# Expert hidden transpose moved from VectorE to TensorE and ScalarE, interleaved first-product columns, and three weight splits moved to GpSimd

**Profile.** The page is one execution under the profiler, slowest core; times in us unless marked ns, Lnnn a source line. Parts: engine busy times, 40 slices in busy tenths (PEclk is TensorE's granted clock), DMA queues, the critical chain, the costliest instruction groups (busy, mean ns, idle before and its releaser), DMA issues.

```text
span 1784.8 us, 30691 instructions
## 1 busy us (share of the span) xinstructions
PE 1377.0 (77%) x13324; PEld 1049.9 (59%) x13324; DVE 603.5 (34%) x865; ACT 435.5 (24%) x577; POOL 107.5 (6%) x29
## 2 busy tenths in 40 slices
PE   3999999889876766766657999988886755765765
PEld 3989999888733333334325999978843422422433
DVE  5758655644111001101004686566420100101002
ACT  5444544443200000000003545444210000000001
POOL 3501101024200000000000010010000000000000
PEclk7999999998988888888886999999888888887887
DMA  9463366434599999999998424662269999999994
GB/s 337 174 210 119 102 226 239 142 126 156 202 426 427 427 428 426 427 427 420 427 428 318 166 95 150 250 238 95 95 249 428 427 426 427 426 427 427 426 427 175
DMA packets 91939, 534.15 MB, mean 299 GB/s; under 512 B 9347, under 2 KB 12699, under 8 KB 65565
## 3 DMA queue, kind: packets, MB, share of 16 engines
q1 hardware_dynamic: 83592, 519.14, 72.2%
q10 hardware_dynamic: 8212, 13.00, 2.1%
HBM read 525.83 MB, written 6.29 MB: 298 GB/s over the span
## 4 chain that ended last, share of the span: by engine, by line
PE 43%; DMA 37%; issue 8%; DVE 8%; ACT 2%; ACTq 0%; POOL 0%; POOLq 0%; SPq 0%; DVEq 0%
DMA ring<-in_w_expert_out 34%; PE banks L1254 21%; PE banks L1558 5%; PE banks L1281 5%; PE banks L1532 3%; PE banks L1517 2%; DMA ring<-in_w_in 2%; PE banks L1569 2%; DMA ring<-in_w_expert_in 2%; DVE m_lo L814 1%; DVE hT L801 1%; DVE arena L1125 1%; PE banks L1415 1%; ACT w_hi L484 1%; DVE stat L798 1%
## 5 line engine op out<-in xcount | busy, mean ns | idle before, releaser
L1517 PE MATMUL banks<-ring,arena 128*32 128x256 f32 x4160 | 296.9, 436 | 147.5 <-DMA ring<-in_w_expert_in 142.5
L1517 PEld LDWEIGHTS banks<-ring,arena 128*32 128x32 f32 x4160 | 137.2, 122 | 288.2 <-DMA ring<-in_w_expert_in 181.0
L1254 PE MATMUL banks<-h_hi,w_hi 128*128 128x256 f32 x848 | 242.6, 286 | 2.4 <-DVEq L759 2.4
L1558 PE MATMUL banks<-ring,arena 128*32 128x256 f32 x2080 | 164.2, 469 | 100.8 <-DMA ring<-in_w_expert_out 87.1
L1254 PE MATMUL banks<-h_hi,w_lo 128*128 128x256 f32 x848 | 240.3, 283 | 0.0
L769 DVE TENSOR_TENSOR w_lo<-ring,w_hi 128x2048 fp32r<-128x2048 f32 (+1 forms) x90 | 185.0, 2055 | 145.4 <-ACTq L471 136.0
L1120 DVE TENSOR_TENSOR arena<-arena,banks 128x128 f32<-128x128 f32 x65 | 18.8, 289 | 593.2 <-ACT arena L726 592.7
L484 ACT CAST w_hi<-ring 128x2048 fp32r<-128x2048 f32 (+1 forms) x114 | 196.9, 1727 | 91.5 <-PE banks L1254 40.0
L1254 PE MATMUL banks<-h_lo,w_hi 128*128 128x256 f32 x720 | 204.1, 283 | 0.0
L726 ACT ACTIVATE arena<-banks 128x128 f32<-128x128 f32 x65 | 18.1, 278 | 737.6 <-PE banks L1517 737.6
L1558 PEld LDWEIGHTS banks<-ring,arena 128*32 128x32 f32 x2080 | 80.7, 130 | 163.1 <-issue 82.3
(11 more groups left out here) (277 smaller groups left out, 1955.8 us busy)
## 6 DMA issues: line engine op xcount, KB each, us to landing
ring<-in_w_expert_in SPq DMA_DIRECT2D x130, 2048.0 KB, 23.6
ring<-in_w_expert_out SPq DMA_DIRECT2D x65, 2048.0 KB, 24.7
ring<-in_w_in SPq DMA_DIRECT2D x24, 2048.0 KB, 8.9
ring<-in_w_xkv SPq DMA_DIRECT2D x8, 2048.0 KB, 12.4
ring<-in_w_branch SPq DMA_DIRECT2D x12, 1024.0 KB, 5.1
ring<-in_w_out SPq DMA_DIRECT2D x4, 2048.0 KB, 7.9
ring<-in_w_xq SPq DMA_DIRECT2D x4, 2048.0 KB, 7.8
ring<-in_w_xo SPq DMA_DIRECT2D x4, 2048.0 KB, 7.8
```

Of the source, the lines that this page charges most:

```text
L1254: ins = pe.matmul(acc, stationary(a, k), moving(b, k), start=k == 0 and n == 0, stop=k == kc - 1 and n == 2)
L1517: ins = pe.matmul(G[32 * j:32 * j + 32, :], xTe[:, k, e * SL:(e + 1) * SL], w[:, k % 4, :, j * P:(j + 1) * P], start=k == 0, stop=k == KC - 1,
L1558: ins = pe.matmul(psum[32 * j:32 * j + 32, 5, 0:T], hhT[:, k * SL:(k + 1) * SL], w[:, k, j * T:(j + 1) * T], start=k == 0, stop=k == 3, ti ...
```

**Starting point.**

| | before |
|---|---|
| median of 3 (lowest, highest) | 1787.23 us (1786.49, 1791.25) |
| profiled execution, its span | 1787.23 us, 1784.8 us |
| TensorE busy | 1377.0 us, 77% |
| VectorE busy | 603.5 us, 34% |
| ScalarE busy | 435.5 us, 24% |
| GpSimd busy | 107.5 us, 6% |
| chain that ended last | TensorE 43%, DMA 37%, issue 8%, VectorE 8% |
| of it, loads of expert_out weights | 34% |

**Computes.**

```python
h = rms_norm(x, mix_norm[l]); q, k, v, u, ... = split_columns(h @ w_in[l])
...
def expert_block(args):                 # xb: tokens of expert e
    xb, e = args
    gu = xb @ w_e1[e]                   # 1024 -> 1024
    return (jax.nn.silu(gu[:, :512]) * gu[:, 512:]) @ w_e2[e]   # 512 -> 1024
x = x + hierarchical_moe(rms_norm(x, ffn_norm[l]), ...)
```

**Change tried.** The hidden tile `hh` is no longer transposed by VectorE's block transpose: TensorE transposes it through PSUM bank 6 and ScalarE copies the result to `hhT`. For the second product's weights to stay as they are, the first product now computes its columns in another order: group j takes columns j, j+4, j+8, ..., so its moving operand is read at every fourth float. Separately, GpSimd makes the low parts of the q and kv pieces of layer 1, in place of VectorE, which made two of them around the additions to x.

```diff
         def by_pool(piece):
             layer, unit, half = piece
-            return unit[:2] in ("xk", "xv") or unit == "br00" or (unit, half) in (("wo0", 1), ("cc", 1))
+            return unit[:2] in ("xk", "xv") or unit == "br00" or (layer > 0 and unit in ("q", "kv")) or (unit, half) in (("wo0", 1), ("cc", 1))
...
                         act.wait_ge(Q["swt_turned"], n0 + (e + 1))
                         act.copy(swt[:, e, :], psum[:, 7, 0:T]).then_inc(Q["swt_ready"], 1)
+                        act.wait_ge(Q["hid_turned"], n0 + (e + 1))
+                        act.copy(hhT, psum[:, 6, T:T + P]).then_inc(Q["hidT_ready"], 1)
...
                         dve.tensor_tensor(hh, sg, psum[:, 4, (e % 2) * T + P:(e % 2) * T + T], ALU.mult).then_inc(Q["hid_ready"], 1)
-                        dve.wait_ge(Q["hid_ready"], n0 + (e + 1))
-                        dve.transpose(hhT.rearrange("p (k s) -> p k s", k=4),
-                                      hh.rearrange("p (r k) -> p k r", k=4)).then_inc(Q["hidT_ready"], 1)
...
-                if layer + 1 < L:
-                    split_to(layer + 1, "q", 0, ahead=0)
                 for i in range(4):
                     add_x(layer, "moe", i)
                     if i:
                         pair_sums(i - 1)
                 pair_sums(3)
-                if layer + 1 < L:
-                    split_to(layer + 1, "q", 1, ahead=0)
...
-                            w = ring[:, slot(e, k // 4), :].rearrange("p (k a b) -> p k a b", k=4, a=2)
+                            w = ring[:, slot(e, k // 4), :].rearrange("p (k a c j) -> p k j a c", k=4, a=2, j=4)
                             for j in range(4):
                                 ins = pe.matmul(G[32 * j:32 * j + 32, :], xTe[:, k, e * SL:(e + 1) * SL],
-                                                w[:, k % 4, :, j * P:(j + 1) * P], start=k == 0, stop=k == KC - 1,
+                                                w[:, k % 4, j], start=k == 0, stop=k == KC - 1,
                                                 tile_position=(0, 32 * j))
...
                         ins.then_inc(Q["swt_turned"], 1)
+                        pe.wait_ge(Q["hid_ready"], n0 + (e + 1))
+                        pe.transpose(psum[:, 6, T:T + P], hh, ident).then_inc(Q["hid_turned"], 1)
                         pe.wait_ge(Q["hidT_ready"], n0 + (e + 1))
```

More of the change, by code:

```diff
@@ L293, in moe_sems @@
                 "sel_ready", "sel_used", "swt_turned", "swt_ready", "gathered", "xe_ready", "gu_ready", "silu_ready",
-                "hid_ready", "hidT_ready", "y_done", "y_copied")}
+                "hid_ready", "hid_turned", "hidT_ready", "y_done", "y_copied")}
         main_sems = moe_sems("main")
```

**Forecast.** The prediction took weight loads to bound most of each mixture-of-experts stage. It summed +1.0 us for the hidden chain and -1.4 and -0.2 us at the hand-over to -0.6 us, expecting 1787 us, range 1784 to 1812.

**After the run.** The edit cost 0.96% of the run time.

The kernel after takes 1806.00 us (median of 5, 1803.07 to 1809.03), the kernel before in the same comparison 1787.56 us. The ratio is 1.0096, 95% interval 1.0081 to 1.0111: slower by 0.96%, about 17 us. The profiled executions span 1801.1 and 1784.8 us, so the two traces differ by 16.3 us.

The account below looks back on a forecast made before the run.

Parts of the forecast that it names:

- the longer chain of the hidden tile: Exposed last blocks of a stage: transpose on TensorE and ScalarE adds 0.3 to 0.5 us, two or three times, +1.0 us.
- the hand-over to layer 1: Between layers: additions to x start earlier, -1.4 us, and the second split leaves the norm's path, -0.2 us.
- the moved splits as free for everybody else: Hand-over: GpSimd takes three splits of about 4.5 us from 953.4; kv ready near 967, before its use.
- The promised gain: Hand-over: without VectorE's 2.29 us first q split, additions to x start near 954.4 instead of 955.80, -1.4 us.
- The prediction's likeliest case: Whole kernel: 1787 us, sum of terms -0.6 us; chance 0.54 of staying within 0.3%.
- its strongest rival: First product: every-fourth-float read doubles its 1.93 us, +3.9 us an expert, about 1805 us; chance of slower 0.42.
- where such a cost shows: Expert stages: slack of some 5 us at full clock hides it; the exposed block and each stage's start pay.
- The rival's further step: Stretches at the low clock, with less slack, become bound by TensorE; part of the about 1805 us.
- the estimated 0.3 to 0.5: Hidden chain: 0.7 to 0.9 us added, 0.40 us VectorE transpose removed, net 0.3 to 0.5 us when exposed.

**Why the prediction of no change was wrong.**

The prediction expected 1787 us: +1.0 us for the longer chain of the hidden tile, -1.6 us at the hand-over to layer 1. The kernel takes 0.96% more (1806.0 against 1787.56 us). Its three parts, each run alone, give +0.45% (the splits on GpSimd), +0.38% (the first product's operand read at every fourth float) and +0.15% (the transpose on TensorE and ScalarE), together 0.98%. So there are two main causes, of about the same size: GpSimd's splits hold up VectorE's additions, and the strided read doubles the first product's matmuls. The prediction took the first to be a gain and gave the second no price in its sum.

**GpSimd's splits hold up VectorE: +8 us, the larger part by the medians.** The prediction took the moved splits as free for everybody else and summed the hand-over to -1.6 us. That step failed. With the three splits alone on GpSimd the kernel took 1796.77 us against 1789.02, and the hand-over, from layer 0's last scatter (the matmuls that add an expert's result to the accumulating banks) to layer 1's first q product, went from 15.7 to 22.1 us; in the kernel with the whole change it takes 21.5 us. In it, the VectorE additions with both operands in SBUF, 0.42 us each before, took 4.42 and 3.19 us and each ended 0.3 us after a GpSimd instruction; with only one split moved, one addition was held (4.08 us) and the kernel took 0.16% more. Additions with an operand in PSUM were not held. That two SBUF operands are what makes the difference is read from these two kinds of operation, not from a run that changes only the operand. The Trainium skill, "SBUF — State Buffer", section "Who interferes with whom", says that a VectorE instruction with two SBUF inputs contends with a GpSimd instruction that reads SBUF; the traces agree, 4.42 us for a 0.42 us addition.

The trace of the kernel before had it already, early on, in one line's durations (ns, shortest, median, longest) and in the timeline:

```profile
L814 DVE SCALAR_TENSOR_TENSOR m_lo<-arena,vec,m_hi x16: 483/486/4815, 24.8 to 409.2; 128x256 fp32r<-128x256 f32 x16
```

```profile
24.14 4.50 POOL L454 TENSOR_TENSOR w_lo<-ring,w_hi 128x2048 fp32r<-128x2048 f32 x1 [23.22 <-ACTq L471]
24.78 16.93 DVE L814 SCALAR_TENSOR_TENSOR m_lo<-arena,vec,m_hi 128x256 fp32r<-128x256 f32 x8 [0.56 <-ACTq L471]
```

This operation also has two operands in SBUF. Its median is 486 ns and its longest 4815 ns, and eight of them take 16.93 us while GpSimd makes three splits (from 24.14 to 28.64 and from 31.61 to 40.80 us). That prices the move: one held operation for each GpSimd instruction that meets one.

**The promised gain was mostly not on the path: -0.3 to -0.9 us in place of -1.4 us.** The additions to x did start earlier once VectorE's first split was gone. But the next operation, ScalarE's squares for the norm, stood behind the third of ScalarE's casts that make the high parts of the weights. With the splits alone moved it began 3.4 us after the start of the last scatter matmul, against 3.7 us before; with the whole change, 2.8 us after it.

**The strided moving operand: +6.8 us.** The prediction's likeliest case gave reading every fourth float no price and kept the doubling as its strongest rival. The doubling is what happened at the full clock: both halves of the first product went from 3.66 to 7.44 us, and with the strided read alone the kernel took 1795.61 us against 1789.02. The rival's 1805 us, near the measured 1806, was right only in the sum, by luck: the stride alone accounts for under half of the loss. The prediction was right on where such a cost shows. In the middle of a stage a unit of weights lands every 4.9 us, 14.7 us for the three of an expert, and hides it. It shows where experts follow each other without waiting: 12.4 in place of 8.4 us an expert at the start of layer 0's experts, when the slots for weights are full. And it shows at the extra block, the further block of an expert with more than 32 slots (first product 7.45 in place of 4.89 us).

The rival's further step, that stretches at the low clock would become bound by TensorE, did not come. A half of the first product took up to 3.64 us in the kernel before where the granted clock was 0.50, the 1.2 GHz level, and 3.81 us with the stride. The strided matmuls take 612 to 668 ns each in the whole trace of the kernel after, at either level, where those before range from 379 to 637 ns. So at the low clock the strided read costs some 0.2 us a half, and not 1.9. With the longer matmuls TensorE's idle times shrank too (its waits for the first product's weights from 600 to 940 us fell from 55.0 to 18.3 us), and the granted clock rose from 0.892 to 0.956 on average. In the Trainium skill, "Advanced Engine Details and Errata", section "SBUF Cachelines", a 16-byte line needs at least two hits to absorb the access latency; the runs agree: two floats used of each four, 3.83 us, one of four, 7.44 us.

**The longer hidden chain: +2.7 us, where +1.0 was forecast.** From VectorE's multiply to the second product it took 0.25 us more, a little under the estimated 0.3 to 0.5. What the prediction's sum lacked is at the end of the kernel. With the transpose alone moved (1791.38 us against 1789.02) the trace shows +3.4 us in the tail after the last expert: TensorE's issue stops for 4.3 us ahead of all eight small matmuls that close the accumulating banks. Before it stopped for 1.3 us ahead of the first six and for 2.7 us ahead of the last two, while VectorE was already adding. A spare transpose of zeros for each expert, which nobody waits for, moved it the same way (tail 20.9 to 24.3 us). So one more instruction for each expert is enough, and no wait that the change adds is needed. What stops the issue there was not tested and stays open.

**What to carry to other kernels.**

Before moving work to GpSimd, look in the trace for the VectorE operations that will run at the same time and have both operands in SBUF, and for any whose longest time is far above its median: each may wait for the GpSimd instruction to end, so only place such work beside VectorE stretches that nothing waits for. A layout that leaves TensorE one float in 16 bytes doubles the matmul in the tiling used here at the full clock; where a permutation of columns is wanted, a step of 8 bytes cost 5%. And a saving on the engine in question counts only up to the next engine's own queue.

**What the runs showed of the hardware.**

- A float32 moving operand of 128x256, four column tiles of 32: 3.66 us for 64 matmuls read without gaps, 3.83 us at every second float, 7.44 us at every fourth, all at the 2.4 GHz clock. Where the granted clock was 0.50 for the first 1.5 us, the read at every fourth took 7.46 us: no longer.
- A VectorE addition of two SBUF operands, 0.42 us, took 3.19 to 4.43 us beside GpSimd subtractions of 4.5 us; with one PSUM operand, 0.69 us in both cases.
- TensorE's mean granted clock rose from 0.892 to 0.956 when its matmuls got longer and its waits shorter, and the second product's matmuls, themselves unchanged, were busy for 125.7 instead of 164.2 us. How much of that shortened the kernel was not separated.
- One more instruction for each expert in TensorE's stream changed where its issue stops: 4.3 us ahead of all eight closing matmuls, in place of 1.3 us ahead of six and 2.7 us ahead of two, +3.4 us at the end of the kernel.
